# A two-layer decoder step on one core: chunk order of the last four down-projection units, place of one rounding, and order of the loads of x

## The edit

The last four V units of a layer are no longer multiplied unit by unit: `last_units` waits for all four, takes chunk after chunk through them, and puts the mean's sums of chunks 0 to 5 between; the last two follow in `norm`. The last fold moves from behind unit 255 to behind unit 252 (of 256, counting U and V), and the last gather from 246 to 243. ScalarE rounds the first K/V unit behind the squares of layer 0's last norm and the second behind that norm's rounding of x, where both stood ahead of the norm. GpSimd issues x's load for one group at the start and each further one 12 steps ahead of the group that needs it, with one semaphore for all, where all six went out together.

```diff
--- before.py
+++ after.py
@@ -110,8 +110,8 @@
 SPREAD_AT = NK - 2 * SETS
 PQ_ROW = 72
 GATED_AT = 84
-FOLD_AT = [160, 180, 200, 216, 236, 255]
-PACE = [(9, 0), (SPREAD_AT, 52), (NK, 92), (246, 2 * STEPS)]
+FOLD_AT = [160, 180, 200, 216, 236, 252]
+PACE = [(9, 0), (SPREAD_AT, 52), (NK, 92), (243, 2 * STEPS)]
 
 
 def pace(q):
@@ -531,7 +531,7 @@
 
         def norm(li):
             if li % 2:
-                for k in range(DC):
+                for k in range(DC - 2, DC):
                     last = add_up(li, k)
             else:
                 last = add_once(li)
@@ -635,7 +635,7 @@
             rows_of = {u_bank(i): i for i in range(NK - 3, NK)}
             pe.wait_ge(sem("gates_applied"), n0 + SETS)
 
-            def v_unit(it, i, first=False, last=False):
+            def v_unit(it, i, first=False):
 
                 pe.wait_ge(landed[i % RING], it * 16 + 16 * ((base + i) // RING + 1))
                 row = w3[:, i, :] if isinstance(it, int) else big[:, bass.ds(it * (RING * TD) + i * TD, TD)]
@@ -643,10 +643,24 @@
                     if first and c in (2, 4, 6):
                         pe.wait_ge(sem("row_gated"), n_r + rows_of[(c // 2 + 2) % 4] - SPREAD_AT + 1)
                     ins = pe.matmul(y_bank(c), ring[:, i % RING, c * P:(c + 1) * P], row,
-                                    start=first and c % 2 == 0, stop=last, skip_group_check=True)
-                    if last and c in (1, 3, 5):
+                                    start=first and c % 2 == 0, stop=False, skip_group_check=True)
+                ins.then_inc(units_used, 1)
+
+            def last_units():
+
+                for k in range(RING):
+                    pe.wait_ge(landed[k], 16 * ((base + NK - RING) // RING + 1))
+                for c in range(DC):
+                    for k in range(RING):
+                        ins = pe.matmul(y_bank(c), ring[:, k, c * P:(c + 1) * P], w3[:, NK - RING + k, :], start=False,
+                                        stop=k == RING - 1, skip_group_check=True)
+                        if c == DC - 1:
+                            ins.then_inc(units_used, 1)
+                    if c in (1, 3, 5):
                         ins.then_inc(sem("y_done"), 1)
-                ins.then_inc(units_used, 1)
+                    if c in (3, 5, 7):
+                        for k in range(c - 3, c - 1):
+                            add_up(2 * L + 1, k)
 
             def v_units(a, b):
 
@@ -677,8 +691,8 @@
                     v_unit(0, k)
                 at = to
                 fold(g)
-            for k in range(at, NK):
-                v_unit(0, k, last=(k == NK - 1))
+            assert at == NK - RING
+            last_units()
             unit[0] += NK
 
 
@@ -1036,11 +1050,13 @@
             act.wait_ge(sem("x_full"), cc.stop)
             act.dma_start(io["y"][:, cc, :], x[:, cc, :]).then_inc(sem("y_out"), 16)
 
-        def norm(li):
+        def norm(li, units=None):
             nc.scalar.activation(root[:, 0:1], col("eps", 0), ACT.Sqrt)
             for c in range(DC):
                 act.wait_ge(sem("ln_centred"), DC * li + c + 1)
                 nc.scalar.activation(sq[:, c, :], x[:, c, :], ACT.Square, scale=D ** -0.5).then_inc(sem("ln_square"), 1)
+            if units is not None:
+                high_at(units)
             act.wait_ge(sem("ln_var"), li + 1)
             nc.scalar.activation(rstd, sum_bank(li, 1), ACT.Sqrt, bias=col("eps", 0)).then_inc(sem("ln_std"), 1)
             for c in range(DC):
@@ -1052,6 +1068,8 @@
                     nc.scalar.activation(x[:, c, :], x[:, c, :], ACT.Identity, bias=b).then_inc(sem("x_full"), 1)
                     if c == DC // 2 - 1:
                         store_y(0)
+            if units is not None:
+                high_at(units + 1)
 
         def x_high(n, c):
 
@@ -1273,9 +1291,7 @@
         high_at(U_PQ[0] + 1)
         norm(0)
         peer(0)
-        high_at(U_KV)
-        high_at(U_KV + 1)
-        norm(1)
+        norm(1, U_KV)
 
         for c in range(2):
             if c == 0:
@@ -1901,15 +1917,21 @@
             xr = io["x_rows"]
             pool.wait_ge(sem("x_stored"), 16 * (L + 1))
             pool.wait_ge(sem("scores_done"), 3 * L + 1)
-            for g in range(GS):
+
+            def spread_x(g):
+
                 pool.dma_start(x_sp[g], bass.AP(xr.tensor, xr.offset + (L * TS + 16 * g) * D,
-                                                [[0, PH], [D, 16], [1, D]])).then_inc(sem(f"x_spread_{g}"), 16)
+                                                [[0, PH], [D, 16], [1, D]])).then_inc(sem("x_spread"), 16)
+
+            spread_x(0)
             pool.wait_ge(sem("scores_done"), 3 * L + 3)
             nc.gpsimd.memset(big[:, SPREAD_AT * TD:NK * TD], 1.0).then_inc(sem("ones_written"), 1)
             parts = -(-GS // FIRST_GROUPS)
             for q in range(2 * STEPS + LEAD):
                 if q < STEPS and q % (TOPK * FIRST_GROUPS) == 0:
                     pool.wait_ge(sem("picks_kept"), parts * L + q // (TOPK * FIRST_GROUPS) + 1)
+                if q < STEPS and q % TOPK == 4 and q // TOPK + 1 < GS:
+                    spread_x(q // TOPK + 1)
                 if q == BUFFERS - 2:
                     pool.wait_ge(sem("picks_kept"), parts * (L + 1))
                 if q < 2 * STEPS:
@@ -1924,7 +1946,7 @@
                 k = q - LEAD
                 if 0 <= k < STEPS:
                     if k % TOPK == 0:
-                        pool.wait_ge(sem(f"x_spread_{k // TOPK}"), 16 * (L + 1))
+                        pool.wait_ge(sem("x_spread"), 16 * (GS * L + k // TOPK + 1))
                     pool.wait_ge(row_landed[k % BUFFERS], rows_in(L, k))
                     b = row_bufs[k % BUFFERS]
                     nc.gpsimd.tensor_tensor(b, b, x_sp[k // TOPK], ALU.mult).then_inc(sem("row_times_x"), 1)
```

## The program it belongs to

```python
def peer(x, w_q, subkeys, u, v):
    q = (xt @ w_q).reshape(T, P_HEADS, 2, D_KEY // 2)
    sc = jnp.einsum('thpc,hpnc->thpn', q, subkeys)
    top_s, top_i = lax.top_k(sc, P_TOPK)
    ...
    ub = jnp.take(u, ib, axis=0)
    a = jax.nn.gelu(jnp.einsum('td,ted->te', xb, ub), approximate=False)
    vb = jnp.take(v, ib, axis=0)
    return jnp.einsum('te,ted->td', a * gb, vb)
...
    x = post_norm(x, h, p['ln_mix_g'][layer], p['ln_mix_b'][layer])
    f = peer(x, ...)
    x = post_norm(x, f, p['ln_ffn_g'][layer], p['ln_ffn_b'][layer])   # layer_norm(alpha * x + f)
```

## The kernel as it stood

| what | value |
|---|---|
| median of 3 runs | 2032.41 us (2029.95 to 2032.86) |
| the profiled execution: time, span | 2033.2 us, 2031.1 us |
| TensorE busy | 1960.4 us, 97% of the span |
| VectorE, ScalarE, GpSimd busy | 1132.1, 601.9, 1134.2 us |
| TensorE waiting for units, matmuls of line 434 | 17.1 us, 18 times, longest 3.7 us |
| TensorE waiting for units, matmuls of line 645 (V units) | 11.9 us, 21 times, longest 1.4 us |
| chain of waits that ended last | TensorE 79%, DMA 13%, VectorE 3%, issue 2% |

### Its profile

How to read it: one execution, slowest core, us unless ns; L and a number is a source line. 1 busy time by engine, 2 the same in 40 slices (tenths; PEclk the granted TensorE clock), 3 DMA queues, 4 the chain that set the end, 5 groups by cost and what they waited for, 6 DMA issues and landing times.

```text
span 2031.1 us, 36343 instructions
## 1 busy us (share of the span) xinstructions
PE 1960.4 (97%) x13324; PEld 1783.0 (88%) x13324; DVE 1132.1 (56%) x2628; ACT 601.9 (30%) x1267; POOL 1134.2 (56%) x840
## 2 busy tenths in 40 slices
PE   9999999999999999999999998999999999999997
PEld 8965456798999999989999887989999999999997
DVE  5425564427997588144444443269984881444443
ACT  6634443252244444400000251522444444000001
POOL 6811111172899999933333360728999999433330
PEclk9999999999999999999999998999999999999999
DMA  7549998646999989999999733469999999999994
GB/s 265 181 157 363 352 355 341 229 163 188 363 362 360 339 317 316 349 406 398 389 382 398 260 114 114 167 185 352 363 363 346 318 316 344 401 395 390 376 395 173
DMA packets 163624, 626.70 MB, mean 309 GB/s; under 512 B 19869, under 2 KB 20613, under 8 KB 154041
## 3 DMA queue, kind: packets, MB, share of 16 engines
q1 hardware_dynamic: 92712, 335.37, 44.7%
q0 software_dynamic: 70288, 288.00, 38.6%
q10 hardware_dynamic: 512, 1.87, 0.3%
HBM read 582.85 MB, written 42.30 MB: 308 GB/s over the span
## 4 chain that ended last, share of the span: by engine, by line
PE 79%; DMA 13%; DVE 3%; issue 2%; ACT 2%; POOL 1%; SPq 0%; POOLq 0%; ACTq 0%; DVEq 0%
PE pa L434 43%; PE pa L645 23%; DMA raw<-in_units 13%; PE pb L434 12%; POOL split L1842 1%; DVE big L1648 1%; ACT big L1305 0%; DVE big L1386 0%; DVE top L1384 0%; DVE xl L1398 0%; POOL split L1850 0%; DVE halves L1648 0%; DVE big L1767 0%; DVE big L1763 0%; PE pb L761 0%
## 5 line engine op out<-in xcount | busy, mean ns | idle before, releaser
L434 PE MATMUL pa<-big,raw 128*128 128x168 f32 (+1 forms) x4736 | 756.1, 320 | 20.1 <-DMA raw<-in_units 17.1
L434 PEld LDWEIGHTS pa<-big,raw 128*128 128x128 f32 x4736 | 709.0, 191 | 56.5 <-issue 13.8
L645 PE MATMUL pa<-big,raw 128*128 (+1 forms) x4096 | 611.1, 309 | 13.2 <-DMA raw<-in_units 11.9
L645 PEld LDWEIGHTS pa<-big,raw 128*128 128x128 f32 x4096 | 585.3, 190 | 36.1 <-issue 32.6
L1570 DVE SCALAR_TENSOR_TENSOR scb<-big,scb 128x1024 f32<-128x1024 f32 x120 | 154.8, 1290 | 193.0 <-DMA big<-in_units,big 193.0
L1922 POOL DMA_INDIRECT big<-in_units,big x126 | 138.9, 1103 | 203.5 <-PE pa L645 117.7
L434 PE MATMUL pa<-xh,split 128*128 128x264 f32 x1184 | 219.3, 285 | 4.2 <-POOL split L1842 2.4
L1021 ACT CAST split<-raw 128x512 fp32r<-128x512 f32 x152 | 87.5, 617 | 411.2 <-DMA raw<-in_units 339.5
L1842 POOL TENSOR_TENSOR split<-raw,split 128x512 fp32r<-128x512 f32 x128 | 163.4, 1299 | 51.6 <-ACT split L1021 51.5
L434 PEld LDWEIGHTS pa<-xh,split 128*128 128x128 f32 x1184 | 183.7, 188 | 7.9 <-issue 4.9
L1930 POOL TENSOR_TENSOR big<-big,x_rows_sb 128x1024 f32<-128x1024 f32 x80 | 189.6, 2370 | 1.5
(11 more groups left out here) (288 smaller groups left out, 2081.4 us busy)
## 6 DMA issues: line engine op xcount, KB each, us to landing
raw<-in_units SPq DMA_DIRECT2D x636, 512.0 KB, 6.2
big<-in_state_in POOLq DMA_DIRECT2D x20, 1024.0 KB, 9.5
out_state_out<-big POOLq DMA_DIRECT2D x20, 1024.0 KB, 9.8
halves<-in_state_in POOLq DMA_DIRECT2D x12, 1024.0 KB, 8.5
out_state_out<-halves POOLq DMA_DIRECT2D x12, 1024.0 KB, 11.5
out_c_prompt<-big POOLq DMA_DIRECT2D x4, 1024.0 KB, 7.3
x_rows_sb<-x_rows POOLq DMA_DIRECT2D x8, 512.0 KB, 11.6
big<-in_skeys POOLq DMA_DIRECT2D x2, 1024.0 KB, 6.9
```

The source lines that it names most:

```text
L434: return pe.matmul(out, lhs, rhs, start=start, stop=stop)
L645: ins = pe.matmul(y_bank(c), ring[:, i % RING, c * P:(c + 1) * P], row, start=first and c % 2 == 0, stop=last, skip_group_check=True)
```

## Measured

The edit cost 1.7% of the run time.

The changed kernel takes 2067.61 us, the median of 3 runs (2065.76 to 2067.68), against 2032.41 us before: 35.2 us more, a ratio of 1.0174 with a 95% interval of 1.0151 to 1.0197.

What follows compares the result with a forecast made beforehand. The prediction took TensorE to bound the kernel where the change acts. Its terms, -7 + 3 + 3 + 2.5 + 1, sum to +2.5 us; it gave 2034.5 us, 8 times in 10 between 2026 and 2041.

Steps and rivals of the forecast that it cites:

- The premise: Where the change acts, TensorE, busy 97% of the span, bounds the kernel; idle rest is mostly waits for weight units.
- The rounding, +2.5 us: In layer 0's last norm: the second K/V unit's later rounding comes some 3 us late for TensorE, costing 2.5 us once.
- The loads of x, -7 us at the stage's start and +3 us later: U stages: loading one group ahead gives back 7 us at the start; later loads on busy DMA engines cost 3 us.
- The last four units, +3 us: Layer ends: the first chunk waits for the last unit's landing, leaving TensorE idle 1.5 us per layer, +3 us.
- The gathers' earlier end, +1 us: V stages: gathers end three units earlier, in a stage full of transfers, costing 1 us.
- The sum: Whole kernel: -7 + 3 + 3 + 2.5 + 1 = +2.5 us, with 2034.5 us predicted.

## Review

### Why the prediction was wrong

The time came out at 2067.6 us, not at 2034.5 (the forecast's terms add up to 2034.9), and outside the range given. **The main cause is that the change put loads, and work that loads stand behind, where TensorE or VectorE had to wait for them, in three places: the K/V stage, the U stages and the layer ends.** In the profiled executions these grew by 12.2, 6.9 and 8.2 of 34.5 us. The largest loss of a single stage is that of the K/V stage: moving ScalarE's rounding of the first two K/V units into the norm, behind its squares and behind its rounding of x, holds back GpSimd's differences (the low parts of these weights) and, through GpSimd's program order, the loads of the key and value windows, the bias and the sinks, without which VectorE does not begin the attention scores. They went out 18.1 us behind the start of centring instead of 1.9 us, and VectorE waited 16.2 us for the last of them. With these loads put ahead of GpSimd's differences in the changed kernel it took 2056.8 us, though the rounding stayed late.

Each of the three parts costs time by itself. In the kernel before, which took 2031.1 us beside them, the loads of x moved alone gave 2048.6 us, the last four units by chunks alone 2046.8 and the rounding moved alone 2043.0. These are 17.5, 15.7 and 11.8 us; their sum of 45.0 is more than the whole change costs (35.2), so they overlap in part or scatter, and which part weighs most in the changed kernel is not settled.

Point by point:

- *The premise: TensorE bounds the kernel where the change acts, so only its work and its waits count.* In the K/V stage the wait that counted was VectorE's, for a load (16.2 us); the prediction looked only at what TensorE waits for directly. It also read TensorE's idle time as mostly waits for units, and those were 29.0 of the 70.7 us in which it was idle.
- *The rounding, +2.5 us.* This step failed by its mechanism. It followed the rounding to TensorE's need for the second unit's differences, and it saw that wait (2.4 us in the trace after the change), without the half clock behind it (a granted clock of 0.50 of full speed from 1174 to 1179 us). It did not ask what stood behind those differences in GpSimd's program. The loads there had 10.2 us to spare before; 16.2 us of delay and 7.9 us of longer landing used that up, and the stage grew by 14.1 us up to the first scores.
- *The loads of x, -7 us at the stage's start and +3 us later.* The gain was there: 253 matmuls in 36 us at a clock of 1.00. The price was sized far too low, and this step failed too: instead of -4 us net, the U stages grew by 6.9 us in the changed kernel, 5.4 us of it waits for units, and by 15.1 us with this part alone. Bytes were counted (0.5 MB at 357 GB/s, 8.8 us for both layers), and two thirds of them taken as hidden; what the later loads did is to hold up units that TensorE was about to need, 9.02 to 11.23 us instead of 7.07 to 7.90, and behind the longest wait the clock fell as well (4.02 us of wait, then 0.60 for 4 us). The kernel before paid once, before the gathers began, with DMA engines 0.88 busy. The Trainium skill says, in "DMA: Bandwidth & Descriptors", section "Issuing engines are not separate DMA queues", that transfers started by different engines run on the same 16 DMA engines and interleave. The trace agrees with that: with the loads of x moved alone, the units of SyncE's queue that were on their way behind three loads issued by GpSimd took 11.23, 9.02 and 9.89 us.
- *The last four units, +3 us.* The wait was foreseen and the size was off: 8.2 us. The wait was 1.8 and 3.0 us instead of 1.5 twice, and the half clock behind it was left out: 0.50 of full speed for 4 us at layer 0's end, 0.57 at layer 1's. With three units by chunks alone, so that one more unit and the fold cover the landing, each layer end was within 0.3 us of the kernel before, with a wait of 0.6 us and a clock of 1.00. In the kernel before, the last four units by chunks also held back ScalarE's first K/V rounding and the squares behind it, 6.6 us from centring to the scores; in the changed kernel the rounding moved behind the squares avoids that. That the interleaved sums remove no TensorE work was right.
- *The gathers' earlier end, +1 us.* The V stages grew by 5.4 us together in the profiled execution. In the two other runs with that pace, the changed kernel with the small loads put early and with the loads of x put back as well, they grew by 2.8 and 3.6 us; in the runs with the old pace the change lay between -2.8 and +3.4 us. No run had this part alone, so its share is open.
- *The sum.* With the loads of x and the small loads put back, the changed kernel took 2046.6 us against 2026.7 for the kernel before beside it: 19.9 of the 35.2 us stayed. In its profiled execution 9.6 us of that lay in the layer ends and 4.2 in the K/V stage; some 6 us are not located.

### What to carry to other kernels

Before an operation is moved, follow every engine that consumes it in program order, and look at what stands behind it in that program, loads above all: their slack before the move (here 10.2 us) is the budget of the move. Here, loads moved from a stretch ahead of the gathers into one where the DMA engines were 0.97 busy held up the transfers that the bounding engine waited for next, and cost more than their own bytes: 9.0 us per layer in the mean of the profiled executions, against an estimate of 4.4 us from bytes. With a ring of four buffers, an order that needs all four at once turned the landing time of the last one into a wait, 1.8 to 3.1 us. Costs that were measured part by part need not add up.

### What the runs showed of the hardware that was not expected

A wait of 1.8 to 3.0 us at a layer's end was followed by a granted clock of 0.50 to 0.58 in the next 4 us, although TensorE had been at 1.00 until the fold ahead of the wait; after a wait of 0.6 us it stayed at 1.00. The same showed elsewhere: 0.50 over 5 us behind a wait of 2.42 us in the K/V stage, 0.60 over 4 us behind one of 4.02 us in a U stage. With the loads of x moved alone, waits of 1.36 and 1.81 us in a U stage left it at 1.00. What makes the difference to the 1.8 us at the layer's end is not shown.

The half kilobyte of sinks took 24.9 us to land behind 4 MB of windows and bias issued just before it from the same engine, and 17.0 us in the kernel before; the loads of that batch landed in the order of their issue. Whether the place behind the large loads or the shape of the small one makes it slow was not tried.
